# Adding the squares of two norms on VectorE before TensorE sums over partitions

## The chip, the cores and the metric

The kernel runs on all 8 cores of one Trainium2 chip, one launch. Each core has a TensorE (matmul; "PE" in the profile, its weight loads "PEld"), a VectorE ("DVE"), a ScalarE ("ACT"), a GpSimd ("POOL") and a SyncE ("SP") that issues the DMAs. The metric is the device time of the slowest core in microseconds (us). Four cores work on each of the two sequences, and no core talks to another: in layer 0 every core computes its whole sequence of 512 tokens, in layer 1 the part that belongs to its own 128 tokens.

## The reference

A trunk of two layers over x of 512 tokens by 1024 features:

```
for l in range(2):
    h = rms_norm(x, norm_attn[l]) @ w_in[l]
    ... attention heads and gated-delta heads ...
    x = x + concat(y_mla, y_gdn) @ w_out[l]
    hn = rms_norm(x, norm_ffn[l])
    x = x + (silu(hn @ w_gate[l]) * (hn @ w_up[l])) @ w_down[l]
return rms_norm(x, norm_final)
```

Here rms_norm(x, g) is x * rsqrt(mean(x*x over the 1024 features) + 1e-6) * g. The change concerns two of these norms: layer 0's norm_ffn and layer 1's norm_attn.

## The kernel before, in words

x lies in SBUF as X, features on the partitions: 8 feature tiles (KD = 8) of 128 partitions x 512 tokens. A product with a weight matrix runs over tiles of 128 output features. For each, the weights of one block (128 x 1024, for the down projection three blocks of 1024, 896 and 896 columns) are loaded by SP into Wraw, rounded on ScalarE into Whi (split_w, L613), and the rest goes into Wlo on GpSimd (low_w, L1041). TensorE then does three matmuls for each of the 128x128 pieces (L1750 to L1752): high by high, low by high, high by low. There are two slots of weights, j = 0 and 1, and two PSUM banks for results. Every engine has its own queue of instructions, in the order of its block of the program; the engines meet at semaphores alone. So what stands in front of a waiting instruction has been done, and what stands behind it waits too.

After the output projection (8 tiles, four pairs) VectorE adds each result tile to X (residual, L1615), ScalarE squares the new tile of X into one of two slots of sq (L915), and TensorE multiplies sq by a 128x128 matrix of ones (sum_squares, L1714), which adds over the partitions; all eight feature tiles accumulate in PSUM bank 7. The two squares of a pair are summed after the next pair's matmuls; after the last pair the four squares 4 to 7 are left. Then ScalarE takes Ln and Exp of the sum (root, L574 and L577), which gives rstd, VectorE multiplies X by it (L1195), and the gate and up projections start.

After the down projection (8 tiles T0 to T7, each of 22 pieces of 128 in the contraction) the same is done for layer 1's first norm, in another order on ScalarE: within tile j it casts the tile's weight blocks r = 0, 1, 2, and then squares tile j - 2 of X (square, L569). The cast of r = 0 of tile j + 1 waits until TensorE has used the block r = 1 of tile j (semaphore down_part), and stands right behind the square. The semaphore sq_used counts the squares that have been read; square k waits until square k - 2 has been, since it goes into the same slot:

```
def square(inp, q0, k):
    e.wait_ge(sq_used, q0 + (k + 1 + (k == 0)))
    e.activation(sq[:, k % 2, :], inp, ACT.Square).then_inc(sq_ready, 1)
```

sq_used starts at 2 (SP raises it at the top), so a square k >= 1 needs k - 1 reads of its own norm. For this norm L966 then casts two weight blocks of layer 1 ahead of root. Its VectorE multiply is L1172. The other norms (layer 0's first, and those of layer 1 behind its first) are not touched.

Of the kernel before, what the change touches and what calls it, by code (L numbers as in the profile page):

```python
# [8 lines left out]
ALU = mybir.AluOpType  # L9
# [5 lines left out]
KD = D // P  # L15
# [22 lines left out]
W_IN, W_Q, W_KV, W_OUT, W_GU, W_DOWN = 20, 2, 2, KD, 2 * NF, 3 * KD  # L38
# [44 lines left out]
N_FFN, SUMS = 1, 2  # L83
Q_FFN, SQUARES = KD, 2 * KD
# [107 lines left out]
def build(nc, xT, w_in, w_q, w_kv, w_out, w_gu, w_down, w_out1, w_gu1, w_down1, par, gains, gain_out, const, own_c, out):  # L192
    _, at = constants()
    with ExitStack() as ctx:
# [29 lines left out]
        sq = take("sq", [P, 2, S])  # L224
        rstd = take("rstd", [P, S])
# [110 lines left out]
        def c(name, rows=slice(0, P)):  # L336
            a, n = at[name]
            return C[rows, a:a + n]
# [55 lines left out]
        ss_bank = bank[7]  # L394

        def sem(name):
# [18 lines left out]
        sq_ready, sq_used, ln_ready, rstd_ready = (  # L415
            sem("sq_ready"), sem("sq_used"), sem("ln_ready"), sem("rstd_ready"))
# [52 lines left out]
        def wait_x(e, it, half):  # L469
            for b in range(2):  # L470
                e.wait_ge(tile_free[b], it * (TILES // 2) + (half * (T_GU // 2) + 1))
# [694 lines left out]
        def _(e):  # L1166
# [10 lines left out]
            for L in range(DEPTH):  # L1177
                it, last_layer = L, L == LAST
                n0, l0, t0 = it * SUMS, it * SPLITS, it * TILES
# [370 lines left out]
                for n in range(NCH):  # L1550
                    st, buf = it * NCH + n, n % 2
                    if n:

                        for d in range(2):
                            g, q = gdn[d], gs[d]
# [9 lines left out]
                    if n + 1 < NCH:  # L1565
                        for d in range(2):
                            g, q = gdn[d], gs[d]
# [16 lines left out]
                    elif n >= NCH // 2:  # L1584
                        for d in range(2):
                            q = gs[d]
# [24 lines left out]
                def residual(t, b, k):  # L1611

                    e.wait_ge(tile_ready, t0 + t + 1)
                    xt = X[:, k, :]
                    e.tensor_tensor(xt, xt, bank[b][:, :], ALU.add).then_inc(tile_free[b], 1)  # L1615

                e.wait_ge(x_loaded, 16)
                for half in range(KD // 2):
                    i = half * 2
                    for j in range(2):  # L1620
                        residual(i + (T_OUT + j), j, i + j)
                wait_x(e, it, 1)
                for k in range(KD):
                    normalise(X[:, k, :], PAR[:, C_NF + k:C_NF + k + 1], N_FFN, L_FFN + k)
# [9 lines left out]

                for j in range(KD):
                    residual(T_DOWN + j, j % 2, j)
                for k in range(KD):
                    normalise_attn(X[:, k, :], GAIN[:, L + 1, k:k + 1], n0 + SUMS, l0 + SPLITS, k)

# [61 lines left out]
        def _(e):  # L1701
# [8 lines left out]
            def sum_squares(ones, n_idx, q_idx, k, slot, first, last):  # L1710
                e.wait_ge(sq_ready, q_idx + (k + 1))
                if first:
                    e.wait_ge(ln_ready, n_idx + 1)
                e.matmul(ss_bank[:, :], ones, sq[:, slot, :], start=first, stop=last).then_inc(sq_used, 1)  # L1714
# [23 lines left out]
            for L in range(DEPTH):  # L1738
# [445 lines left out]
                dense_both(B_OUT, T_OUT, 4, L_Y - 4)  # L2184
                dense_pair(1, B_OUT, T_OUT)

                def ffn_sums(i, first=False, last=False):
                    for j in range(2):
                        sum_squares(c("ones"), n0 + N_FFN, q0, i * 2 + (Q_FFN + j), j, first and j == 0, last and j == 1)

                ffn_sums(0, first=True)
                for i in range(2, W_OUT // 2):
                    dense_pair(i, B_OUT, T_OUT)
                    ffn_sums(i - 1)
                ffn_sums(W_OUT // 2 - 1, last=True)
                dense_both(B_GU, T_GU, 0, L_FFN)
                for f in range(1, NF):
                    dense_pair(f, B_GU, T_GU)
# [10 lines left out]
                            mm.then_inc(tile_ready if r == 2 else down_part, 1)  # L2209
                            k0 += nk  # L2210

                def attn_sums(i):
                    for k in range(2 * i, 2 * i + 2):
                        sum_squares(c("ones"), n0 + SUMS, q0 + SQUARES, k, k % 2, k == 0, k == KD - 1)

                down_pair(0)
                for i in range(1, KD // 2):
                    down_pair(i)
                    attn_sums(i - 1)
                attn_sums(KD // 2 - 1)  # L2220


            l0, b0 = LAST * SPLITS, LAST * BLOCKS
# [113 lines left out]
```

## Time and profile before

| what | value |
|---|---|
| runs of the kernel (3) | 1366.21, 1458.4, 1471.68 us; median 1458.4 us |
| profiled execution, span of the slowest core (core 6) | 1344.6 us |
| spans of the eight cores | 1341.9 to 1344.6 us |
| lowest run less that span | 21.6 us |
| TensorE busy | 1173.2 us, 87% |
| VectorE / ScalarE / GpSimd busy | 570.4 / 561.2 / 436.1 us |
| the two projections with the changed norms | about 436 to 486 us and 738 to 871 us of the span |

The page gives the span of the profiled execution, first to last instruction, and no time of its own beside it. The lowest of the runs is 1366.21 us, 21.6 us above the span; it is taken as that execution's own time. The three runs lie 105 us apart though they are the same program.

How to read it: "busy" is time with an instruction in progress. A line of the timeline has the start, the length, the engine, the line of the kernel, the operation with output and inputs, how many were merged, and in brackets the idle time before it and who ended that. Each 32-bit matmul with ones stands in the profile as two records, so "x4" of L1714 is two such matmuls.

### The profile page before, as it was taken

The numbers are of one execution on the slowest core, as the hardware profiler recorded it, in microseconds if no ns is written. First come the engines' busy times: TensorE is split into PE (matmuls) and PEld (weight loads), VectorE is DVE, ScalarE is ACT, GpSimd is POOL, SyncE is SP. The second block draws the span as 40 slices with busy tenths as digits, with TensorE's granted clock in tenths as the row PEclk, the third lists the DMA queues.
The fourth block names the chain that finished last, engine by engine and source line by source line (L and its number), as shares of the span: only waits on it lengthen the run. The fifth ranks groups of instructions, "written<-read, shape, count | busy, mean of one in ns | idle before, by whom it ended". The sixth has DMA issues, their size and how long they took to land.

```text
span 1344.6 us, 20907 instructions; the slowest of 8 cores (1341.9 to 1344.6 us)
## 1 busy us (share of the span) xinstructions
PE 1173.2 (87%) x8912; PEld 894.9 (67%) x8912; DVE 570.4 (42%) x867; ACT 561.2 (42%) x808; POOL 436.1 (32%) x281
## 2 busy tenths in 40 slices
PE   2899787799998989999999999879969867987987
PEld 1676664334786757888888877657859436866765
DVE  0446989645123120000000000065799760427976
ACT  3685437355113243322223122356634513127766
POOL 2543326100310455555555433354434101300000
PEclk9999899899999989999999999989975778998999
DMA  4111211000030212222333232211222001136995
GB/s 147 48 64 63 63 56 40 1 2 1 2 96 2 74 52 91 97 94 95 95 102 97 86 103 86 76 62 48 80 63 64 0 0 48 39 92 203 323 322 168
DMA packets 31853, 109.09 MB, mean 81 GB/s; under 512 B 3728, under 2 KB 3856, under 8 KB 31760
## 3 DMA queue, kind: packets, MB, share of 16 engines
q1 hardware_dynamic: 31760, 107.74, 25.2%
q8 instruction: 71, 1.16, 0.4%
q14 instruction: 22, 0.18, 0.1%
HBM read 107.20 MB, written 0.52 MB: 80 GB/s over the span
## 4 chain that ended last, share of the span: by engine, by line
PE 67%; DVE 16%; ACT 7%; issue 4%; DMA 3%; POOL 2%; SPq 0%; DVEq 0%; ACTq 0%
PE banks L1750 13%; PE banks L1752 13%; PE banks L1751 13%; PE banks L1837 6%; PE banks L1708 5%; PE banks L1977 2%; DVE TT L1341 2%; DVE INV_A L1306 2%; PE banks L2126 2%; PE banks L1721 2%; PE banks L1992 2%; PE banks L1722 2%; PE banks L1723 2%; DMA RAW<-w_gu 2%; PE banks L1714 1%
## 5 line engine op out<-in xcount | busy, mean ns | idle before, releaser
L1041 POOL TENSOR_TENSOR Wlo<-Wraw,Whi 128x1024 fp32r<-128x1024 f32 (+2 forms) x120 | 278.6, 2323 | 407.1 <-ACT Whi L613 407.1
L1750 PE MATMUL banks<-H_hi,Whi 128*128 128x512 f32 x656 | 270.5, 412 | 48.2 <-POOL H_lo L1027 18.7
L613 ACT ACTIVATE Whi<-Wraw 128x1024 fp32r<-128x1024 f32 (+2 forms) x120 | 123.3, 1029 | 370.6 <-PE banks L1752 370.3
L1751 PE MATMUL banks<-H_lo,Whi 128*128 128x512 f32 x656 | 262.6, 400 | 0.0
L1752 PE MATMUL banks<-H_hi,Wlo 128*128 128x512 f32 x656 | 261.9, 399 | 0.0
L1750 PEld LDWEIGHTS banks<-H_hi,Whi 128*128 128x128 f32 x656 | 127.5, 194 | 86.3 <-issue 38.3
L1751 PEld LDWEIGHTS banks<-H_lo,Whi 128*128 128x128 f32 x656 | 128.0, 195 | 27.8 <-issue 2.2
L1752 PEld LDWEIGHTS banks<-H_hi,Wlo 128*128 128x128 f32 x656 | 127.5, 194 | 27.9
L1632 DVE TENSOR_TENSOR tmp<-SG,banks 128x512 f32<-128x512 f32 x22 | 15.1, 688 | 221.9 <-PE banks L1752 214.9
L1708 PE MATMUL banks<-C 128*128 128x128 f32 (+1 forms) x354 | 86.4, 345 | 1.3 <-DVE rest L1563 0.9
L1615 DVE TENSOR_TENSOR X<-X,banks 128x512 f32<-128x512 f32 x16 | 11.0, 688 | 159.8 <-PE banks L1752 159.8
L1750 PE MATMUL banks<-A_hi,Whi 128*128 128x512 f32 x176 | 70.3, 399 | 0.0
L1752 PE MATMUL banks<-A_hi,Wlo 128*128 128x512 f32 x176 | 69.5, 395 | 0.0
L1751 PE MATMUL banks<-A_lo,Whi 128*128 128x512 f32 x176 | 69.5, 395 | 0.0
L1708 PEld LDWEIGHTS banks<-C 128*128 128x128 f32 x354 | 52.3, 193 | 18.7 <-issue 8.4
L1096 POOL MEMSET st<- 128x256 f32 x4 | 1.1, 312 | 157.0 <-PE banks L2054 78.9
L1184 DVE TENSOR_TENSOR Wlo<-RAW,Whi 128x1024 fp32r<-128x1024 f32 x38 | 46.1, 1228 | 10.8 <-ACT Whi L606 10.7
L893 ACT ACTIVATE vn<-banks 128x256 f32<-128x256 f32 x32 | 12.3, 384 | 88.8 <-PE banks L1837 88.8
L1184 DVE TENSOR_TENSOR W2lo<-RAW,W2hi 128x1024 fp32r<-128x1024 f32 x36 | 43.9, 1224 | 9.7 <-ACT W2hi L606 8.2
L606 ACT ACTIVATE Whi<-RAW 128x1024 fp32r<-128x1024 f32 x38 | 40.0, 1059 | 12.4 <-PE banks L1723 7.4
L606 ACT ACTIVATE W2hi<-RAW 128x1024 fp32r<-128x1024 f32 x36 | 38.0, 1060 | 12.4 <-PE banks L1723 7.0
L1047 POOL TENSOR_TENSOR H_lo<-tmp,H_hi 128x512 fp32r<-128x512 f32 (+1 forms) x16 | 17.4, 1107 | 73.6 <-ACT H_hi L621 73.5
(275 smaller groups left out, 2162.8 us busy)
## 6 DMA issues: line engine op xcount, KB each, us to landing
Wraw<-w_gu SPq DMA_DIRECT2D x44, 512.0 KB, 3.5
RAW<-w_gu SPq DMA_DIRECT2D x44, 512.0 KB, 8.9
Wraw<-w_in SPq DMA_DIRECT2D x40, 512.0 KB, 3.5
RAW<-w_down SPq DMA_DIRECT2D x22, 512.0 KB, 9.8
Wraw<-w_down SPq DMA_DIRECT2D x16, 448.0 KB, 3.2
Wraw<-w_out SPq DMA_DIRECT2D x8, 512.0 KB, 3.8
Wraw<-w_down SPq DMA_DIRECT2D x8, 512.0 KB, 3.4
RAW<-w_out SPq DMA_DIRECT2D x8, 512.0 KB, 7.7
```

The lines of the kernel that those rows point to most:

```text
L606: e.activation(WHI[i % AHEAD], RAW1[i % RAW_SLOTS][:, :], ACT.Copy).then_inc(w_hi, 1)
L613: e.activation(Whi[:, slot, 0:width], Wraw[:, slot, 0:width], ACT.Copy).then_inc(w_hi, 1)
L1041: e.tensor_tensor(Wlo[:, slot, 0:width], Wraw[:, slot, 0:width], Whi[:, slot, 0:width].bitcast(F32), ALU.subtract).then_inc(w_lo, 1)
L1184: e.tensor_tensor(WLO[i % AHEAD], RAW1[i % RAW_SLOTS][:, :], WHI[i % AHEAD].bitcast(F32), ALU.subtract)\
L1306: e.transpose(dst, KK[rows, d, :, cols_of(b)].rearrange("p u i -> p i u")).then_inc(inv_step, 1)
L1341: e.transpose(dst.rearrange("p u i -> p i u"), own).then_inc(tt_ready, 1)
L1708: e.matmul(dst, c("ones"), c("ones") if dst.shape[-1] == P else c("rope"), start=True, stop=True)
L1721: e.matmul(dst, act[0], w[0][:, at_c], start=first, stop=False)
L1750: e.matmul(out_, w[0], a[0], start=first, stop=False)
L1751: e.matmul(out_, w[0], a[1], start=False, stop=False)
L1752: return e.matmul(out_, w[1], a[0], start=False, stop=last)
L1837: mm = e.matmul(dst[rows, q], lhs[rows, q], rhs[rows, q], start=True, stop=True)
```

## The change

For the two norms, VectorE now adds the squares of feature tiles 0 to 6 in rstd (unused at that time), and TensorE multiplies by ones twice: once the sum, once the last square. The adds stand in VectorE's queue behind the residuals: after the output projection behind each pair's second residual (squares of the pair before), after the down projection behind residual j (square j - 3).

```diff
@@ VectorE
+                def add_square(q, k):
+
+                    e.wait_ge(sq_ready, q + k + 1)
+                    if k == 1:
+                        e.tensor_tensor(rstd[:, :], sq[:, 0, :], sq[:, 1, :], ALU.add).then_inc(sq_used, 2)
+                    elif k:
+                        e.wait_ge(sq_used, q + k + 2)
+                        e.tensor_tensor(rstd[:, :], rstd[:, :], sq[:, k % 2, :], ALU.add).then_inc(sq_used, 1)
+
+                q0 = it * SQUARES
                 for half in range(KD // 2):
                     i = half * 2
                     for j in range(2):
                         residual(i + (T_OUT + j), j, i + j)
+                    for k in range(i - 2, i) if half else ():
+                        add_square(q0 + Q_FFN, k)
+                add_square(q0 + Q_FFN, KD - 2)
...
                 for j in range(KD):
                     residual(T_DOWN + j, j % 2, j)
+                    if j >= 3:
+                        add_square(q0 + SQUARES, j - 3)
+                for k in range(KD - 3, KD - 1):
+                    add_square(q0 + SQUARES, k)
@@ TensorE
-                def ffn_sums(i, first=False, last=False):
-                    for j in range(2):
-                        sum_squares(c("ones"), n0 + N_FFN, q0, i * 2 + (Q_FFN + j), j, first and j == 0, last and j == 1)
-
-                ffn_sums(0, first=True)
+                def all_squares(n_idx, q_idx):
+
+                    e.wait_ge(sq_used, q_idx + KD + 1)
+                    e.wait_ge(ln_ready, n_idx + 1)
+                    e.matmul(ss_bank[:, :], c("ones"), rstd[:, :], start=True, stop=False)
+                    sum_squares(c("ones"), n_idx, q_idx, KD - 1, 1, False, True)
+
                 for i in range(2, W_OUT // 2):
                     dense_pair(i, B_OUT, T_OUT)
-                    ffn_sums(i - 1)
-                ffn_sums(W_OUT // 2 - 1, last=True)
+                all_squares(n0 + N_FFN, q0 + Q_FFN)
...
-                down_pair(0)
-                for i in range(1, KD // 2):
+                for i in range(KD // 2):
                     down_pair(i)
-                    attn_sums(i - 1)
-                attn_sums(KD // 2 - 1)
+                all_squares(n0 + SUMS, q0 + SQUARES)
```

In VectorE's queue, from the last residuals of the down projection to the norm of layer 1 (L1632 and L1645 are the multiply after the gate and up projections, before and now):

```order
-L1632 TENSOR_TENSOR tmp<-SG,banks 128x512 [waits lo_ready,tile_free0,tile_ready] x22
-L1615 TENSOR_TENSOR X<-X,banks 128x512 [waits tile_ready] x8
+L1645 TENSOR_TENSOR tmp<-SG,banks 128x512 [waits lo_ready,tile_free0,tile_ready] x22
+L1615 TENSOR_TENSOR X<-X,banks 128x512 [waits tile_ready] x4
+L1615 TENSOR_TENSOR X<-X,banks 128x512 [waits tile_ready,sq_ready]
+L1622 TENSOR_TENSOR rstd<-sq 128x512 [waits sq_ready]
+L1615 TENSOR_TENSOR X<-X,banks 128x512 [waits tile_ready]
+L1625 TENSOR_TENSOR rstd<-rstd,sq 128x512 [waits sq_used,sq_ready]
+L1615 TENSOR_TENSOR X<-X,banks 128x512 [waits tile_ready]
+L1625 TENSOR_TENSOR rstd<-rstd,sq 128x512 [waits sq_used,sq_ready]
+L1615 TENSOR_TENSOR X<-X,banks 128x512 [waits tile_ready]
+L1625 TENSOR_TENSOR rstd<-rstd,sq 128x512 [waits sq_used,sq_ready] x3
```

Eight residuals in a row have become residuals with adds between them: the first add (squares 0 and 1) stands behind the fifth residual, that of tile T4.

In ScalarE's queue, which is the same before and now, from the second block of tile T4 to the second block of T5 (sq_used is raised by TensorE before, by VectorE now):

```order
L613 ACTIVATE Whi<-Wraw 128x896 [waits tile_ready,w_loaded1]
L613 ACTIVATE Whi<-Wraw 128x896 [waits down_part_used,w_loaded0]
L569 ACTIVATE sq<-X 128x512 [waits sq_used,tile_free0]
L613 ACTIVATE Whi<-Wraw 128x1024 [waits down_part_used,w_loaded1]
L613 ACTIVATE Whi<-Wraw 128x896 [waits tile_ready,w_loaded0]
```

Nothing has moved: square 2 (L569) stands ahead of the cast of T5's first block (128x1024).

In TensorE's queue at the end of the output projection, before:

```order
L1750 MATMUL banks<-H_hi,Whi 128x512
L1751 MATMUL banks<-H_lo,Whi 128x512
L1752 MATMUL banks<-H_hi,Wlo 128x512
L1714 MATMUL banks<-sq,C 128x512 x4
L1750 MATMUL banks<-H_hi,Whi 128x512
```

and now, where L1767 to L1769 are the same three matmuls:

```order
L1767 MATMUL banks<-H_hi,Whi 128x512
L1768 MATMUL banks<-H_lo,Whi 128x512
L1769 MATMUL banks<-H_hi,Wlo 128x512
L2208 MATMUL banks<-rstd,C 128x512
L1731 MATMUL banks<-sq,C 128x512
L1767 MATMUL banks<-H_hi,Whi 128x512
```

Four matmuls with ones at the end have become two, and the pairs of them between the projection's tiles are gone.

## Rows read from the trace of the kernel before

**Rows 1.** The page: span, and TensorE's busy time, share and instructions.

```profile
span 1344.6 us, 20907 instructions; the slowest of 8 cores (1341.9 to 1344.6 us)
PE 1173.2 (87%) x8912; PEld 894.9 (67%) x8912; DVE 570.4 (42%) x867; ACT 561.2 (42%) x808; POOL 436.1 (32%) x281
```

**Rows 2.** Chain that ended last, in order of time: start us, us, what.

```profile
457.27 1.72 PE banks L1714 x4
...
482.56 1.73 PE banks L1714 x4
...
799.84 1.72 PE banks L1714 x4
...
864.61 1.73 PE banks L1714 x4
```

**Rows 3.** Timeline of VectorE in the output projection: start us, us, what.

```profile
451.87 0.69 DVE L1615 TENSOR_TENSOR X<-X,banks 128x512 f32<-128x512 f32 x1 [6.67 <-PE banks L1752]
457.31 0.69 DVE L1615 TENSOR_TENSOR X<-X,banks 128x512 f32<-128x512 f32 x1 [4.75 <-PE banks L1752]
464.51 0.69 DVE L1615 TENSOR_TENSOR X<-X,banks 128x512 f32<-128x512 f32 x1 [6.52 <-PE banks L1752]
```

**Rows 4.** Timeline of VectorE, down projection: residuals of tiles T3 and T4.

```profile
799.88 0.69 DVE L1615 TENSOR_TENSOR X<-X,banks 128x512 f32<-128x512 f32 x1 [14.71 <-PE banks L1752]
816.92 0.69 DVE L1615 TENSOR_TENSOR X<-X,banks 128x512 f32<-128x512 f32 x1 [16.36 <-PE banks L1752]
```

**Rows 5.** Timeline of ScalarE, down projection, tile T4.

```profile
807.22 0.95 ACT L613 ACTIVATE Whi<-Wraw 128x896 fp32r<-128x896 f32 x1 [6.34 <-PE banks L1752]
808.08 0.62 ACT L569 ACTIVATE sq<-X 128x512 f32<-128x512 f32 x1
812.10 1.06 ACT L613 ACTIVATE Whi<-Wraw 128x1024 fp32r<-128x1024 f32 x1 [3.41 <-PE banks L1752]
816.98 0.95 ACT L613 ACTIVATE Whi<-Wraw 128x896 fp32r<-128x896 f32 x1 [3.82 <-PE banks L1752]
```

**Rows 6.** Timeline of GpSimd, the same stretch: the low part of T5's first block.

```profile
813.24 2.40 POOL L1041 TENSOR_TENSOR Wlo<-Wraw,Whi 128x1024 fp32r<-128x1024 f32 x1 [2.86 <-ACT Whi L613]
```

**Rows 7.** Timeline of a dense stretch of layer 1: TensorE after an idle time.

```profile
1303.36 0.66 PE L2244 MATMUL banks<-C,ACTT 128*128 128x128 f32 x2 [5.79 <-DVE A_lo L1668]
```

**Rows 8.** Stretches: busy time per engine, granted clock, DMA share, GB/s.

```profile
core 6: us, PE busy (x) PEld busy (x) DVE busy (x) ACT busy (x) POOL busy (x), PEclk, DMA share, GB/s
492.00:500.00 8.00, 7.14 (x16) 5.14 (x17) 5.08 (x5) 2.52 (x4) 5.42 (x5) 0.50 0.00 0
...
1303.00:1306.00 3.00, 2.64 (x8) 2.19 (x9) 0.97 (x3) 0.38 (x1) 0.00 (x0) 0.50 0.98 335
1306.00:1310.00 4.00, 4.00 (x18) 3.29 (x17) 2.17 (x2) 2.76 (x3) 0.00 (x0) 0.97 0.85 303
```

**Rows 9.** Timeline of ScalarE, end of the output projection.

```profile
482.66 1.06 ACT L613 ACTIVATE Whi<-Wraw 128x1024 fp32r<-128x1024 f32 x1 [4.38 <-PE banks L1752]
483.62 1.38 ACT L915 ACTIVATE sq<-X 128x512 f32<-128x512 f32 x2
...
486.32 0.69 ACT L574 ACTIVATE rstd<-banks,C 128x512 f32<-128x512 f32 x1
```

**Rows 10.** Timeline of GpSimd, the same stretch.

```profile
483.79 2.35 POOL L1041 TENSOR_TENSOR Wlo<-Wraw,Whi 128x1024 fp32r<-128x1024 f32 x1 [3.04 <-ACT Whi L613]
```

**Rows 11.** Timeline of VectorE and GpSimd, head outputs of layer 0, just before.

```profile
434.45 2.49 POOL L1047 TENSOR_TENSOR H_lo<-tmp,H_hi 128x512 fp32r<-128x512 f32 x2 [35.31 <-ACT H_hi L621]
435.82 1.68 DVE L1606 TENSOR_TENSOR tmp<-PRJ 128x512 f32<-128x512 f32 x1 [1.20 <-POOL H_lo L1047]
438.19 0.69 DVE L1606 TENSOR_TENSOR tmp<-PRJ 128x512 f32<-128x512 f32 x1
438.24 3.05 POOL L1047 TENSOR_TENSOR H_lo<-tmp,H_hi 128x512 fp32r<-128x512 f32 x2 [1.29 <-ACT H_hi L621]
```

**Rows 12.** The instructions of L1714: ns min/median/max, first and last start.

```profile
L1714 PE MATMUL banks<-sq,C x48: 590/592/1193, 16.0 to 867.6; 128*128 128x512 f32 x48
```

**Rows 13.** Timeline of ScalarE, end of the down projection.

```profile
866.42 0.63 ACT L569 ACTIVATE sq<-X 128x512 f32<-128x512 f32 x1 [0.23 <-PE banks L1714]
866.96 1.99 ACT L966 ACTIVATE Whi<-Wraw 128x1024 fp32r<-128x1024 f32 x2
...
870.26 0.69 ACT L574 ACTIVATE rstd<-banks,C 128x512 f32<-128x512 f32 x1
```

More of the change, by code:

```diff
@@ L2210, in down_pair @@
                             k0 += nk
-                def attn_sums(i):
-                    for k in range(2 * i, 2 * i + 2):
-                        sum_squares(c("ones"), n0 + SUMS, q0 + SQUARES, k, k % 2, k == 0, k == KD - 1)
-                down_pair(0)
-                for i in range(1, KD // 2):
+                for i in range(KD // 2):
                     down_pair(i)
-                    attn_sums(i - 1)
-                attn_sums(KD // 2 - 1)
+                all_squares(n0 + SUMS, q0 + SQUARES)
             l0, b0 = LAST * SPLITS, LAST * BLOCKS
```

## The prediction

> **What bounds the kernel now.** I read the page first: TensorE is busy 87% of the span of 1344.6 us [rows 1]. Next I read the chain of waits inside the two projections that the change touches. It runs through TensorE all the way, and the matmuls with ones are links of it: a pair of them (x4, since each stands as two records) takes 1.72 us at 457.27 and at 799.84 [rows 2], between tiles of the projection. The timeline of VectorE says the same from outside: residuals come 5.44 us apart within a pair of tiles (451.87 to 457.31) and 7.20 us apart across a pair of sums (457.31 to 464.51), 1.76 us more [rows 3]. So here TensorE's own work sets the time, and what is taken off it counts in full, as long as casts and low parts keep up. At the two ends (482.56 and 864.61) four such matmuls follow [rows 2], and a serial chain begins: square, sum, Ln, Exp, multiply. The trace was then read for who must free the two slots of squares.
>
> **Sums taken out of the stream.** After the output projection's second and third pair, and again after the down projection's second and third pair, two matmuls with ones go. That is 4 x 1.72 = 6.9 us off [rows 2]; all four stand where TensorE bounds.
>
> **A new wait in the down projection.** Square 2 needs one read of the squares 0 and 1. Before, TensorE read them after T3. Now the first read is the add of squares 0 and 1, which stands in VectorE's queue behind the residual of T4. ScalarE reaches square 2 in the middle of T4 (808.08 before), and T4 ends at 816.92 [rows 4, 5]. So ScalarE now waits there to the end of T4, and behind it stands the cast of T5's first block, which before ran at 812.10, in time for GpSimd's low part to end at 815.64 [rows 5, 6]. From the end of T4 TensorE now waits for a chain: residual 0.69 [rows 4], add 0.69 (the 128x512 add of two SBUF operands, undisturbed [rows 11]), square 0.62, cast start to GpSimd's start 813.24 - 812.10 = 1.14, low part 2.40 [rows 5, 6]. Sum 5.54, with hand-offs 5.6 us. Before, this wait was zero: 815.64 lies ahead of T4's end at 816.92 [rows 4]. It comes once: the first add frees two slots, the add of square 2 runs behind T5's residual, and square 4 asks for it only in T6; squares 5 and 3 have a tile in hand likewise. SP's queue is not held up: T5's first block lies in Wraw by then, as its cast could start at 812.10 [rows 5].
>
> **The clock after that wait.** The trace has no stall in this projection. The nearest is one in layer 1: 5.79 us idle, then a dense stream [rows 7]. The granted clock was 0.50 from 1303 to 1306 and 0.97 from 1306 on [rows 8]. Half speed (1.2 instead of 2.4 GHz) over the 2.9 us or so from 1303.36 loses about 1.4 us. Bounds: 0 if the clock holds, and 4 us if it stays low as long as from 492 to 500 [rows 8]. I take 1.4, as that row has the same length of idle and the same kind of stream behind it.
>
> **The end of the output projection.** Let the last tile end at 482.6 as before. VectorE does the residual until 483.3, then the add of square 4 until 484.0. GpSimd wants to start a low part of 2.35 us at 483.79 [rows 10]. Rows 11 show that the two engines do not overlap on such operands: an add of 0.69 took 1.68 when it began at 435.82, inside GpSimd's pair that ended at 436.94, and GpSimd's pair took 3.05 instead of 2.49 when it began at 438.24, inside an add. So GpSimd, already waiting, goes next, 484.0 to 486.3, and the add of square 5 ends at 487.0. Square 7 needs that slot: 487.1 to 487.7; the add of square 6 runs beside it, to 487.7. Then the two matmuls with ones. At full clock they end at 487.8 + 1.72 + 0.1 = 489.6, and Ln, which began at 486.32 [rows 9], is 3.3 us later. But TensorE has then been idle 5.2 us, close to the 5.79 of rows 7, and at half clock a pass takes 1193 ns instead of 592 [rows 12], so the pair takes 3.4: Ln is 5.0 us later. I take 5.0. Bounds: +1.0 if the add of square 5 gets in ahead of GpSimd (adds end at 485.4, matmuls at 487.3), +5.0 otherwise.
>
> The Trainium skill, SBUF — State Buffer, section "Who interferes with whom", says that a VectorE instruction with two SBUF inputs contends with a GpSimd instruction that reads SBUF, and that the one that issues first holds the port for the whole instruction. By the undisturbed row alone the whole sum would be 4.0 us lower than what I forecast; by that rule it is what I forecast, and it speaks against putting these adds beside the low parts.
>
> **The end of the down projection.** No low part runs there. Residual 864.65 to 865.34, add 4 to 866.03, add 5 to 866.72, so square 7 starts at 866.75, where before it started at 866.42 [rows 13]. The two casts behind it (1.99) and the table load push Ln by the same 0.3 us, from 870.26. The two matmuls run 867.5 to 869.3 at full clock, hidden beside the casts; at half clock they would end at 871.0 and cost 0.8. I take 0.3; bounds 0 and 0.8. The casts cover them: without the casts this end would look like the other.
>
> **Elsewhere nothing.** VectorE gets 12 adds (6 a norm) of 0.69 us, 8.3 us beside 570.4 busy [rows 1], in stretches where it mostly waits for TensorE [rows 3, 4]. In the output projection squares 2 to 5 wait for adds too, up to 5 us, but the next cast comes only one tile (5.44 us) later [rows 3], so that cover just holds; if it didn't, each miss would cost up to 1 us.
>
> **Sum.** -6.9 + 5.6 + 1.4 + 5.0 + 0.3 = +5.4 us. Against the profiled execution's own time of 1366.2 that is 1371.6. The median of the runs shown, 1458.4, lies 92.2 above that execution; since a median of runs is what will be compared, I put the change on it: 1458.4 + 5.4 = 1463.8, say 1464.
>
> **Rivals.**
> - *Adds get in ahead of GpSimd.* Everything as above, but the first end costs 1.0: +1.4, 1459.8. For it: VectorE's next add follows its predecessor at once. Against: rows 11, where whoever came later waited.
> - *The stall does not come.* If square 2 is free in time, terms two and three go: -6.9 + 5.0 + 0.3 = -1.6, or -5.6 with the cheap end: 1452.8 to 1456.8, faster than before. Against: the count of sq_used and the order of VectorE's queue.
> - *The stall comes at every tile from T5 on.* If the adds of squares 2 and 3 also came a tile too late for squares 4 and 5, T6 and T7 would wait 5.6 + 1.4 each: +5.4 + 14.0 = +19.4, 1477.8, slower. It decides from the point where an add stands behind the residual of the very tile in which its slot is asked for; by my count each has one tile in hand.
> - *Clock.* The low clock lasts 8 us after the stall instead of 2.9: +2.6 more, 1466.4.
>
> **Chances.** Forecast 0.45; adds first 0.2; no stall 0.13; stall at each tile 0.07; longer low clock 0.1; something not seen 0.05. The forecast's own range, with its bounds, is 1459 to 1469. A median that is set beside 1458.4 is of runs that themselves lie between 1366.21 and 1471.68, far wider than the cases; so the range goes from the lowest run with the fastest case (1366.2 - 5.6 = 1360) to the highest with the forecast (1471.7 + 5.4 = 1477, and 1478 holds the third rival on the median). What can be told from no change is 2%, 29 us. All the cases lie within it; the few hundredths outside it are for what I haven't seen: faster 0.03, within 0.94, slower 0.03.
>
> **What would show it.** In the profile of the changed kernel: no matmul with ones between tiles; residuals after a pair 5.4 us apart in the output projection. TensorE idle about 5.6 us before T5, released by GpSimd's Wlo, with ScalarE's square 2 waiting for VectorE, and granted clock 0.5 behind it; no such idle before T6 and T7. At the first end one add of about 3 us instead of 0.69, and passes with ones near 1.19 us. At the second end Ln about 0.3 us later after the last residual. Wrong would be: T5 without idle (my count of reads is off), or adds of 0.69 beside GpSimd (no exclusion).

## The result

The changed kernel took 1385.03 us in the median of 4 runs (1379.79 to 1387.44); one more run of the kernel before came beside them, 1368.76. The ratio is **1.0122, 95% interval 1.0091 to 1.0154**: slower, by less than 2%. The single runs of before scatter up to 1471.68 because in some executions the cores of a die are slowed; the ratios here leave such runs out, the medians don't.

In a later comparison with more runs the same pair gave **1.0052 (1.0002 to 1.0102)**. The two intervals just overlap. Much of what follows is about why these two ratios differ.

The page of the changed kernel, first its span and the busy times, then the granted clock in 40 slices of the span:

```profile
span 1383.1 us, 20884 instructions; the slowest of 8 cores (1368.6 to 1383.1 us)
...
PE 1214.4 (88%) x8888; PEld 923.6 (67%) x8888; DVE 584.0 (42%) x879; ACT 561.1 (41%) x808; POOL 436.0 (32%) x281
...
PEclk9898778778888998999999999988975788998999
```

and the clock line of the kernel before:

```profile
PEclk9999899899999989999999999989975778998999
```

TensorE has 24 records fewer than in [rows 1] and is busy 41 us longer. Twelve matmuls with ones are gone (two records each), so the extra time isn't from work. It shows in the clock line: slices 5 to 13 stand at 0.7 to 0.8, where before has 0.8 to 0.9. A row of stretches for each kernel puts a number on it (columns: stretch, length, busy time of the five engines, granted clock, DMA share, GB/s). The changed kernel (core 1, its slowest):

```profile
91.00:450.00 359.00, 334.33 (x3023) 222.26 (x3023) 199.58 (x336) 140.91 (x239) 81.86 (x66) 0.79 0.11 33
```

and before (core 6, its slowest):

```profile
91.00:420.00 329.00, 292.14 (x3026) 195.56 (x3024) 197.56 (x336) 139.82 (x236) 80.04 (x64) 0.96 0.12 36
```

Nearly the same TensorE instructions (3023 and 3026) take 30 us longer at a mean clock of 0.79 instead of 0.96. All of them lie ahead of the first changed instruction. On cores 2 to 7 only a part of the low clock lies there; they show it a second time in layer 1, behind the changed part. Core 2 of the same execution:

```profile
1161.00:1371.00 210.00, 189.69 (x1370) 156.35 (x1370) 123.37 (x158) 109.87 (x143) 14.63 (x22) 0.78 0.55 178
```

The prediction has no term for any of this, and experiment 1 takes it up.

**The changed stretches.** First the end of the output projection, timeline of VectorE (start, length, what, idle before and who ended it):

```profile
497.55 0.69 DVE L1615 TENSOR_TENSOR X<-X,banks 128x512 f32<-128x512 f32 x1 [4.75 <-PE banks L1769]
498.16 3.54 DVE L1625 TENSOR_TENSOR rstd<-rstd,sq 128x512 f32<-128x512 f32 x2
502.99 0.69 DVE L1615 TENSOR_TENSOR X<-X,banks 128x512 f32<-128x512 f32 x1 [1.29 <-PE banks L1769]
508.43 0.69 DVE L1615 TENSOR_TENSOR X<-X,banks 128x512 f32<-128x512 f32 x1 [4.75 <-PE banks L1769]
509.04 4.28 DVE L1625 TENSOR_TENSOR rstd<-rstd,sq 128x512 f32<-128x512 f32 x3
```

Residuals are now 5.44 us apart also from one pair to the next (497.55 to 502.99), where [rows 3] had 7.20: the sums are out of the stream. The adds cost more than 0.69 each: two take 3.54, three take 4.28. GpSimd and ScalarE in the same stretch:

```profile
509.63 2.35 POOL L1041 TENSOR_TENSOR Wlo<-Wraw,Whi 128x1024 fp32r<-128x1024 f32 x1 [3.04 <-ACT Whi L613]
```

```profile
509.82 0.63 ACT L915 ACTIVATE sq<-X 128x512 f32<-128x512 f32 x1 [0.27 <-DVE rstd L1625]
512.62 0.63 ACT L915 ACTIVATE sq<-X 128x512 f32<-128x512 f32 x1 [2.17 <-DVE rstd L1625]
...
517.01 0.69 ACT L574 ACTIVATE rstd<-banks,C 128x512 f32<-128x512 f32 x1 [2.46 <-PE banks L1731]
```

GpSimd's low part started at 509.63, in the last 0.1 us of the first add, and as far behind the last residual as before (1.20 us). The second add started 0.19 us after GpSimd did and took 2.69 us; its end, and with it square 7, came after the low part's end at 511.98. At the end of the down projection, where no low part runs, the three adds there take 2.28 us instead of 4.28:

```profile
899.91 2.28 DVE L1625 TENSOR_TENSOR rstd<-rstd,sq 128x512 f32<-128x512 f32 x3
```

Ln starts 8.58 us behind the last residual. Before, it was 3.72, from [rows 9] and this residual:

```profile
482.60 0.69 DVE L1615 TENSOR_TENSOR X<-X,banks 128x512 f32<-128x512 f32 x1 [4.75 <-PE banks L1752]
```

TensorE, now:

```profile
513.37 1.89 PE L2208 MATMUL banks<-rstd,C 128*128 128x512 f32 x2 [4.98 <-DVE rstd L1625]
515.06 1.91 PE L1731 MATMUL banks<-sq,C 128*128 128x512 f32 x2
522.74 0.77 PE L1767 MATMUL banks<-H_hi,Whi 128*128 128x512 f32 x1 [5.77 <-POOL H_lo L1047]
```

It idled 4.98 us and then did both matmuls with ones in 3.6 us, where [rows 2] has 1.72 for two.

Now tile T5 of the down projection, VectorE, ScalarE, GpSimd and TensorE:

```profile
845.94 0.69 DVE L1615 TENSOR_TENSOR X<-X,banks 128x512 f32<-128x512 f32 x1 [14.79 <-PE banks L1769]
846.54 0.69 DVE L1622 TENSOR_TENSOR rstd<-sq 128x512 f32<-128x512 f32 x1
868.63 0.69 DVE L1615 TENSOR_TENSOR X<-X,banks 128x512 f32<-128x512 f32 x1 [21.40 <-PE banks L1769]
```

```profile
836.12 0.95 ACT L613 ACTIVATE Whi<-Wraw 128x896 fp32r<-128x896 f32 x1 [4.65 <-PE banks L1769]
847.32 0.63 ACT L569 ACTIVATE sq<-X 128x512 f32<-128x512 f32 x1 [10.25 <-DVE rstd L1622]
847.86 1.88 ACT L613 ACTIVATE Whi<-Wraw 128x1024 fp32r<-128x1024 f32 x2
```

```profile
848.98 4.40 POOL L1041 TENSOR_TENSOR Wlo<-Wraw,Whi 128x1024 fp32r<-128x1024 f32 x2 [9.71 <-ACT Whi L613]
```

```profile
851.42 0.76 PE L1767 MATMUL banks<-A_hi,Whi 128*128 128x512 f32 x1 [5.58 <-issue]
```

This is the forecast stall link by link: square 2 waited 10.25 us for the add that stands behind T4's residual (845.94); cast, low part and T5's first matmul follow. The reader should note the last bracket. The profile puts the 5.58 us down to "issue", no engine at all; who was really waited for must be read from ScalarE's and GpSimd's rows. The stretch behind it ran at half clock, as in [rows 8]:

```profile
848.00:855.00 7.00, 3.58 (x9) 2.85 (x10) 0.00 (x0) 1.74 (x2) 4.40 (x2) 0.51 0.32 76
```

### The profile page after: what moved, and what is told of

Same layout as the page of the kernel before. It is cut to its first block, busy times and chain, and to the rows that moved or that the text cites. A ratio compares the mean times of both kernels' runs of the same rounds, so it can differ in the third digit from the quotient of the medians.

```text
span 1383.1 us, 20884 instructions; the slowest of 8 cores (1368.6 to 1383.1 us)
## 1 busy us (share of the span) xinstructions
PE 1214.4 (88%) x8888; PEld 923.6 (67%) x8888; DVE 584.0 (42%) x879; ACT 561.1 (41%) x808; POOL 436.0 (32%) x281
## 4 chain that ended last, share of the span: by engine, by line
PE 71%; DVE 15%; ACT 6%; issue 4%; DMA 3%; POOL 1%; SPq 0%; DVEq 0%; ACTq 0%
PE banks L1767 14%; PE banks L1768 13%; PE banks L1769 13%; PE banks L1854 5%; PE banks L1725 5%; PE banks L1994 2%; PE banks L2009 2%; PE banks L2143 2%; PE banks L1738 2%; PE banks L1740 2%; DVE INV_A L1306 2%; PE banks L1739 2%; DVE TT L1341 2%; DMA RAW<-w_gu 1%; DVE banks L1325 1%
## 5 line engine op out<-in xcount | busy, mean ns | idle before, releaser
L1767 PE MATMUL banks<-H_hi,Whi 128*128 128x512 f32 x656 | 276.1, 421 | 40.9 <-POOL H_lo L1027 14.9
L1768 PE MATMUL banks<-H_lo,Whi 128*128 128x512 f32 x656 | 268.2, 409 | 0.0
L1769 PE MATMUL banks<-H_hi,Wlo 128*128 128x512 f32 x656 | 267.5, 408 | 0.0
L1767 PEld LDWEIGHTS banks<-H_hi,Whi 128*128 128x128 f32 x656 | 131.3, 200 | 80.5 <-issue 34.3
L1768 PEld LDWEIGHTS banks<-H_lo,Whi 128*128 128x128 f32 x656 | 131.9, 201 | 28.8 <-issue 2.4
L1769 PEld LDWEIGHTS banks<-H_hi,Wlo 128*128 128x128 f32 x656 | 131.2, 200 | 28.7
L1645 DVE TENSOR_TENSOR tmp<-SG,banks 128x512 f32<-128x512 f32 x22 | 15.1, 688 | 221.8 <-PE banks L1769 214.9
L1725 PE MATMUL banks<-C 128*128 128x128 f32 (+1 forms) x354 | 93.1, 367 | 1.1 <-DVE rest L1563 0.9
L1767 PE MATMUL banks<-A_hi,Whi 128*128 128x512 f32 x176 | 70.3, 400 | 5.6 <-issue 5.6
L1769 PE MATMUL banks<-A_hi,Wlo 128*128 128x512 f32 x176 | 70.0, 398 | 0.0
L1725 PEld LDWEIGHTS banks<-C 128*128 128x128 f32 x354 | 56.4, 208 | 19.7 <-issue 8.9
L1994 PE MATMUL banks<-KH,QH 128*128 128x512 f32 x64 | 41.6, 740 | 1.7 <-ACT PEXP L826 1.7
L1767 PEld LDWEIGHTS banks<-A_hi,Whi 128*128 128x128 f32 x176 | 33.5, 190 | 13.9 <-issue 6.0
```

The source lines that it names most:

```text
L1725: e.matmul(dst, c("ones"), c("ones") if dst.shape[-1] == P else c("rope"), start=True, stop=True)
L1767: e.matmul(out_, w[0], a[0], start=first, stop=False)
L1768: e.matmul(out_, w[0], a[1], start=False, stop=False)
L1769: return e.matmul(out_, w[1], a[0], start=False, stop=last)
L1994: e.matmul(bank[2 + j % 2][:, :], QH[:, hp * 2 + odd, j * P:(j + 1) * P], KH[:, hp * 2 + odd, :], start=True, stop=True).then_inc(sc_ready, 1)
```

## The experiments

Each is timed beside the kernel before on the same chip, in three sessions, each on another chip. Two measures are used besides the ratio. **Stretches**, in us, are read from the timelines as means over the cores of one profile that never show a clock of 0.81: *out* from the first to the last residual of the output projection, *end 1* from there to the first gate-up matmul, *down* and *end 2* likewise (to layer 1's first matmul). Most of them repeat from core to core within 0.1 us. Where TensorE idles longer and its clock falls, they don't: *end 1* then spreads by 0.2 to 0.3 us (in e4 and e5 by 1.0 and 1.1), *down* with its wait before T5 by 0.2 to 0.6, *end 2* by up to 0.4 (e5: 0.6). In e8, which has the same adds but no long idle time at end 1, that stretch repeats within 0.01 us. **Quiet cores** are those of all timed runs with a mean clock of at least 0.925 (before) or 0.918 (the others, whose extra idle lowers the mean); their spans scatter with a deviation of 2.3 to 3.7 us. Before had 1343.6 (92 cores), 1343.9 (133) and 1344.2 (164) in the three sessions.

| kernel | ratio (95%) | quiet cores | out | end 1 | down | end 2 | sum against before |
|---|---|---|---|---|---|---|---|
| before | | 1343.6 to 1344.2 | 40.07 | 9.45 | 110.97 | 11.18 | |
| a1 before, copy | 0.998 (0.9933 to 1.0028) | 1343.8 | 40.06 | 9.45 | 110.97 | 11.17 | 0.0 |
| a2 changed | too few runs | 1352.4 | 36.54 | 14.39 | 115.07 | 11.97 | +6.3 |
| a3 changed | 1.0052 (1.0002 to 1.0102) | 1352.0 | 36.54 | 14.28 | 115.11 | 11.95 | +6.2 |
| e1 down adds earlier | 0.9928 (0.9895 to 0.9962) | 1340.7 | 36.53 | 14.37 | 107.80 | 10.79 | -2.2 |
| e2 output projection alone | 0.9965 (0.9915 to 1.0016) | 1344.1 | 36.53 | 14.34 | 110.97 | 11.18 | +1.4 |
| e3 down projection alone | 0.9986 (0.9948 to 1.0024) | 1346.9 | 40.08 | 9.45 | 115.56 | 11.58 | +5.0 |
| e4 out adds earlier | 1.0038 (0.9991 to 1.0084) | 1348.0 | 36.53 | 13.38 | 115.44 | 11.60 | +5.3 |
| e5 both earlier | 1.0003 (0.9941 to 1.0065) | 1340.9 | 36.54 | 13.32 | 107.81 | 10.94 | -3.1 |
| e6 three sums | 0.9915 (0.9870 to 0.9961) | 1338.3 | 36.54 | 9.44 | 107.81 | 10.78 | -7.1 |
| e6b three sums again | 0.9942 (0.9899 to 0.9985) | 1338.4 | 36.55 | 9.45 | 107.80 | 10.79 | -7.1 |
| e7 squares earlier | 0.9992 (0.9935 to 1.0049) | 1345.1 | 36.55 | 8.68 | 115.45 | 10.79 | -0.2 |
| e8 clock kept | 1.0000 (0.9952 to 1.0048) | 1347.9 | 36.53 | 12.70 | 115.73 | 11.60 | +4.9 |

### 1. Is the 0.81 clock the change's doing? (a1, a2, a3)

a1 is the kernel before, unchanged; a2 and a3 are the changed kernel, unchanged. No diff.

> The kernel before, unchanged, timed beside itself. In the profile of the changed kernel the granted clock stood at 0.8125 for 263 to 341 us of layer 0, nearly all ahead of the first changed instruction; in the profile of before it was never there. Theory A (the 0.8125 is a state of the chip and has nothing to do with the change): this copy shows 0.8125 in its profile or in some of its runs (mean clock 0.88 to 0.90 instead of 0.93), and its runs spread by some 10 to 15 us over 1366. Theory B (the change brings it): the copy keeps 0.93 in every run, ratio 1.000 within 0.002.

> The changed kernel again, on the same chip as the copy of before. Theory A: ratio to before 1.004 to 1.006 where both have the same clock ahead of the changed part, that is 6 to 8 us; the two changed stretches differ from before by -3.6 (output projection), +4.6 (its end), +4 to +5 (down projection), +0.7 (its end). Theory B: ratio near 1.012 again and mean clock 0.88 to 0.90 in every run, with the copy of before at 0.93.

The copy of before shows it too. Spans and mean clocks of its cores:

```profile
core 0: 1372.5 us, clock 0.898
core 1: 1372.8 us, clock 0.898
core 2: 1345.1 us, clock 0.932
core 3: 1342.9 us, clock 0.934
core 4: 1366.5 us, clock 0.911
core 5: 1366.9 us, clock 0.914
core 6: 1342.8 us, clock 0.932
core 7: 1340.5 us, clock 0.934
```

Cores come in pairs here: 0 and 1, and 4 and 5, are 24 to 30 us behind the rest of their own die. The low clock comes in stretches of about 160 us: cores 0 and 1 have two of them (from 55 and from 462 us), cores 4 and 5 one (from 514 us). A dense stretch of the gate and up projections of the same execution, core 4 and then core 6 (columns as above):

```profile
520.00:670.00 150.00, 150.00 (x573) 124.69 (x572) 8.25 (x12) 37.47 (x48) 72.10 (x36) 0.81 0.27 83
```

```profile
520.00:670.00 150.00, 150.00 (x664) 124.24 (x663) 8.94 (x13) 43.07 (x56) 84.63 (x42) 1.00 0.31 96
```

At 0.81 the core gets through 573 matmuls, at 1.00 through 664, with both busy throughout. The Trainium skill, TensorE: Matmul & The Clock Gate, section "Seeing it yourself", describes such a state, 13/16 of full speed from a limit on peak current; it says that the whole die is taken there. This case agrees on the level and not on the die: a1's cores 2 and 3 stayed at 0.932 while 0 and 1 had 0.898.

Theory A holds in its main part: the copy of before has it. The stretches of a2 differ from before by -3.5, +4.9, +4.1 and +0.8 us, near what was expected. And the changed kernel isn't hit more often: in the first session 22 of 48 cores of a2 were quiet, 92 of 200 of before (46% each); in the third 59 of 96 of a3, 164 of 280 of before (61% and 59%).

> The changed kernel a third time, in more rounds, for its cost apart from the 0.8125 clock. On cores that never show 0.8125 the runs so far gave spans of 1343.7 us before (92 and 133 of them) and 1352.4 changed (22). Theory (local cost of 6.3 us plus chance in layer 1): undisturbed cores 1350 to 1353, ratio 1.005 to 1.007. Rival (the change costs 12 us or more by itself, as the first comparison's 1.012 says): undisturbed cores above 1355 and ratio above 1.009.

The ratio came out at 1.0052, near what the local cost says (6.2 us of 1367 is 0.45%), and quiet cores at 1352.0, 7.8 us over before. The quiet cores put the rival with 12 us or more out; the ratio's interval, which reaches 1.0102 (14 us), doesn't by itself. Of the first comparison's 1.2%, some half or more is then put down to the 0.81 clock: in the profiled run of the changed kernel every core had a mean clock of 0.881 to 0.893, in the other three runs none was above 0.913, and before had two runs in the comparison. That this was chance is the reading that fits; that it was chance isn't shown, and what sets the 0.81 off, with the same program, stays open.

Quiet cores are 7.8 to 8.8 us over before, and the four stretches explain 6.2 to 6.3. The other 2 us lie in layer 1, from end 2 to the end: 471.7 and 472.4 us, against 469.8 and 468.4 in the two profiles of before. The experiments below have 466.5 to 471.4 there without a pattern that follows the edits, and their quiet cores lie between 2.0 us below (e3) and 1.8 us above (e6) what their stretches give. So whole spans, even of quiet cores, don't resolve 2 us here. I leave those 2 us open.

### 2. The stall before T5 (e1, e3)

e1 puts each add of the down projection one residual earlier.

```diff
-                    if j >= 3:
-                        add_square(q0 + SQUARES, j - 3)
-                for k in range(KD - 3, KD - 1):
-                    add_square(q0 + SQUARES, k)
+                    if j >= 2:
+                        add_square(q0 + SQUARES, j - 2)
+                add_square(q0 + SQUARES, KD - 2)
```

> Changed kernel, in the down projection the add of square j - 2 instead of j - 3 behind residual j; output projection as in the changed kernel. My theory: no idle before T5, first down residual to layer 1's first matmul about 118.8 us instead of 126.9 (before: 122.1); output projection 50.9 us as in the changed kernel. Together 2 us below before (ratio 0.9985). Rival (cause of the stall elsewhere): 126.9 us stays.

The stall is gone. Down and end 2 together are 118.6 us instead of 127.0. VectorE, where residuals are 15.40 apart now:

```profile
839.84 0.69 DVE L1615 TENSOR_TENSOR X<-X,banks 128x512 f32<-128x512 f32 x1 [14.04 <-PE banks L1768]
...
855.24 0.69 DVE L1615 TENSOR_TENSOR X<-X,banks 128x512 f32<-128x512 f32 x1 [14.11 <-PE banks L1768]
```

TensorE has no wait left in the whole projection. Ratio 0.9928, quiet cores 3.2 us below before; the stretches give -2.2. So one place earlier in VectorE's queue was worth 8.4 us (7.3 in the tiles, 1.2 at the end, where one add less is left), more than the 6.8 us of matmuls that the change took out of the stream. The interval of the ratio lies below what 2.2 us give (0.9984), so the ratio holds something besides; the quiet cores are the better measure here.

e3 has the change in the down projection alone (the output projection's sums are before's).

```diff
-                    for k in range(i - 2, i) if half else ():
-                        add_square(q0 + Q_FFN, k)
-                add_square(q0 + Q_FFN, KD - 2)
...
+                ffn_sums(0, first=True)
                 for i in range(2, W_OUT // 2):
                     dense_pair(i, B_OUT, T_OUT)
-                all_squares(n0 + N_FFN, q0 + Q_FFN)
+                    ffn_sums(i - 1)
+                ffn_sums(W_OUT // 2 - 1, last=True)
```

> The change in the down projection alone; the output projection sums on TensorE as before. Expected: first down residual to layer 1's first matmul 126 to 127 us against 122.1, with TensorE idle 5.6 us before T5; output projection 49.5 us as before; +4 to +5 us, ratio 1.0035.

Down 115.56 and end 2 11.58: 127.1, +5.0 against before; out and end 1 are before's within 0.01. TensorE's waits in that projection (who was waited for: total, times, longest):

```profile
PE banks L1764 <- issue: 5.6, 1, 5.6
```

The ratio of 0.9986 (0.9948 to 1.0024) can't tell +3.7 per mille from nothing; quiet cores are +3.0.

### 3. The output projection and its end (e2, e4, e8)

e2 has the change in the output projection alone: the same kind of edit the other way round, attn_sums and down_pair as before, the adds behind the down residuals gone.

```diff
-                    if j >= 3:
-                        add_square(q0 + SQUARES, j - 3)
-                for k in range(KD - 3, KD - 1):
-                    add_square(q0 + SQUARES, k)
...
-                all_squares(n0 + SUMS, q0 + SQUARES)
+                    attn_sums(i - 1)
+                attn_sums(KD // 2 - 1)
```

> The change in the output projection alone; the down projection sums on TensorE as before. Expected: first residual to first gate-up matmul 50.9 us against 49.5 before, down projection 122.1 as before; +1.4 us, ratio 1.001. If the change itself lowered the clock of layer 0 ahead of it, this would be seen here as 0.8125 in the profile with before at 1.0.

Out 36.53 and end 1 14.34, together 50.87 against 49.52: +1.4. The saving of 3.5 us in the stream is all given back at the end of it. Neither the ratio nor the quiet cores (+0.2) resolve it. No core showed 0.81 in this profile.

e4 puts the adds of the pair before ahead of the pair's second residual, so that one add is left at the end.

```diff
-                    for j in range(2):
-                        residual(i + (T_OUT + j), j, i + j)
+                    residual(i + T_OUT, 0, i)
                     for k in range(i - 2, i) if half else ():
                         add_square(q0 + Q_FFN, k)
+                    residual(i + (T_OUT + 1), 1, i + 1)
```

> Changed kernel, in the output projection the adds of the pair before stand ahead of the pair's second residual; down projection as in the changed kernel. Theory of exclusion (an add of two SBUF operands and GpSimd's low part go one after the other): one add is left at the end, it asks at about 1.75 us after the last residual's start and waits for the low part that runs from 1.19 to 3.54, so the matmuls with ones start at about 4.3 us and not 4.9: end 12 to 13.5 us instead of 14.3 (before 9.45). Rival (adds simply cost 0.69 each): the matmuls with ones start at 2.5 us, and the end takes 9.7.

End 1 is 13.38 (13.32 in e5), the theory's 12 to 13.5 and not the rival's 9.7. VectorE and GpSimd, core 4:

```profile
491.57 0.69 DVE L1615 TENSOR_TENSOR X<-X,banks 128x512 f32<-128x512 f32 x1 [1.30 <-PE banks L1769]
493.24 2.42 DVE L1625 TENSOR_TENSOR rstd<-rstd,sq 128x512 f32<-128x512 f32 x1 [0.98 <-ACT sq L915]
```

```profile
492.77 2.34 POOL L1041 TENSOR_TENSOR Wlo<-Wraw,Whi 128x1024 fp32r<-128x1024 f32 x1 [3.04 <-ACT Whi L613]
```

A single add takes 2.42 us here instead of 0.69. It began 0.47 us after GpSimd's low part and ended 0.55 us after it. Moving two of three adds away saves only 1.0 us, since the one left still meets GpSimd. The mean hides two values: 12.7 to 12.8 us on cores 0, 5 and 7 and 13.7 on the others. On core 0 the granted clock fell only within the matmuls with ones, after the first of them; on core 1, with the same idle time of 4.2 us, it had fallen before they began.

e8 is the changed kernel with five more matmuls of constants on TensorE while it waits; nothing reads them.

```diff
+                    e.wait_ge(ln_ready, n_idx + 1)
+                    for _ in range(5 if n_idx == n0 + N_FFN else 0):
+                        e.matmul(ss_bank[:, :], c("ones"), c("rope"), start=True, stop=True)
                     e.wait_ge(sq_used, q_idx + KD + 1)
-                    e.wait_ge(ln_ready, n_idx + 1)
                     e.matmul(ss_bank[:, :], c("ones"), rstd[:, :], start=True, stop=False)
```

> Changed kernel with five more 32-bit matmuls of constants on TensorE at the end of the output projection, while it waits for the adds; nothing reads them. They take some 4.3 us of an idle time of 5.0. Theory (of the 14.4 us from last residual to first gate-up matmul, 1.7 are the two matmuls with ones at half clock): they now run in 1.9 us and the stretch falls to 12.6. Rival (the clock has no part): 14.4 stays, or grows if the extra work is in the way.

End 1 falls from 14.28 to 12.70. TensorE:

```profile
483.18 1.13 PE L2210 MATMUL banks<-rstd,C 128*128 128x512 f32 x2 [0.69 <-DVE rstd L1625]
```

The two records of one matmul with ones take 1.13 us instead of 1.89, with an idle time of 0.69 instead of 4.98 before them, and the adds take as long as in the changed kernel. So of the 4.9 us by which end 1 grew, 1.6 to 1.7 are half clock after an idle time and 3.2 are the adds.

### 4. A version that keeps the gain (e5, e6, e6b)

e5 joins the edits of e1 and e4.

> Changed kernel, adds one place earlier: behind the down projection's residual j the add of square j - 2 (not j - 3), in the output projection the adds of the pair before stand ahead of the pair's second residual. My theory: square 2 no longer waits for T4's end, so T5 starts without idle (down projection 126.9 to about 118.8 us from its first residual to layer 1's first matmul), and the output projection's end is shorter by about 2.5 us because one add instead of three is left there, still behind GpSimd's low part (first residual to first gate-up matmul 50.9 to about 48.3). Sum about 10 us below the changed kernel, 3 us below before: ratio 0.997. Rival (the stall before T5 comes from something else, such as the loading of the blocks): the idle of 5.6 us stays, ratio above 1.002.

Stretches -3.1 us and quiet cores -2.7, down 107.81 without stall. The ratio of 1.0003 is too wide to see 3 us.

e6 starts from e5. VectorE adds squares 0 to 5, and TensorE multiplies by ones three times.

```diff
-                add_square(q0 + Q_FFN, KD - 2)
...
-                add_square(q0 + SQUARES, KD - 2)
...
-                    e.wait_ge(sq_used, q_idx + KD + 1)
+                    e.wait_ge(sq_used, q_idx + KD)
                     e.wait_ge(ln_ready, n_idx + 1)
                     e.matmul(ss_bank[:, :], c("ones"), rstd[:, :], start=True, stop=False)
+                    sum_squares(c("ones"), n_idx, q_idx, KD - 2, 0, False, False)
                     sum_squares(c("ones"), n_idx, q_idx, KD - 1, 1, False, True)
```

> As the one with adds earlier, but VectorE adds squares 0 to 5 only, and TensorE multiplies by ones three times: the sum, square 6, square 7. No add then stands at either end of a projection. My theory: the ends take what they took before (last residual to first matmul 9.45 and 11.17 us), the stream of the two projections is 6.9 us shorter: ratio 0.995, 7 us below before. Rival (the ends are longer through TensorE's clock, not through the adds): the first end stays above 12 us.

End 1 is before's 9.45 within 0.01, and the whole is -7.1 us by the stretches, as expected. One matmul with ones more at each end costs nothing. TensorE in e6b shows why: it multiplies the sum right behind the last tile, and waits 0.87 us for square 6 before it does the other two.

```profile
477.89 1.02 PE L2205 MATMUL banks<-rstd,C 128*128 128x512 f32 x2
479.78 1.98 PE L1728 MATMUL banks<-sq,C 128*128 128x512 f32 x4 [0.87 <-ACT sq L915]
```

Ratio 0.9915, quiet cores -5.3.

> Three matmuls with ones, adds one place earlier, again: local stretches shorter than before by 3.5 + 3.2 + 0.4 = 7.1 us; undisturbed cores 1336 to 1339 against 1343.7; ratio 0.994 to 0.997.

Ratio 0.9942 (0.9899 to 0.9985), quiet cores 1338.4 against 1344.2. Both times the interval lies below 1: this kernel beats before and the change. It is inside 2% all the same.

### 5. One step too far (e7)

e7 takes e6 and puts ScalarE's squares earlier: square i behind the cast that follows tile i, and in the down projection square j - 1 in tile j.

```diff
-                    for j in range(2):
                         e.wait_ge(tile_free[j], it * (TILES // 2) + (half + (T_OUT // 2 + 2)))
...
-                    if j >= 2:
-                        wait_tile_out(e, it, T_DOWN + j - 2)
-                        square(X[:, j - 2, :], q0 + SQUARES, j - 2)
+                    if j >= 1:
+                        wait_tile_out(e, it, T_DOWN + j - 1)
+                        square(X[:, j - 1, :], q0 + SQUARES, j - 1)
-                for k in range(KD - 2, KD):
+                for k in range(KD - 1, KD):
```

> As the one with three matmuls, and ScalarE squares one tile earlier too: in the output projection square i stands behind the cast that follows tile i, not behind both casts; in the down projection square j - 1 in tile j, not j - 2. One square is then left at each end. Theory (each end is the serial chain of ScalarE): last residual to next first matmul 9.44 to about 8.7 in the output projection, 10.8 to about 10.1 in the down projection, or 1.4 us below the three matmuls in all; undisturbed cores about 1336. Rival (the ends hang on TensorE): no difference.

End 1 is 8.68 against a forecast of 8.7. End 2 did not move (10.79, forecast 10.1); why is open. And I had overlooked the slot again: square 2 now stands in T3, and its slot comes free with the add behind T3's residual. The stall is back, one tile earlier:

```profile
796.99 0.69 DVE L1614 TENSOR_TENSOR X<-X,banks 128x512 f32<-128x512 f32 x1 [14.79 <-PE banks L1765]
797.59 0.68 DVE L1621 TENSOR_TENSOR rstd<-sq 128x512 f32<-128x512 f32 x1
820.15 0.69 DVE L1614 TENSOR_TENSOR X<-X,banks 128x512 f32<-128x512 f32 x1 [21.87 <-PE banks L1765]
```

```profile
798.65 0.63 ACT L569 ACTIVATE sq<-X 128x512 f32<-128x512 f32 x1 [10.52 <-DVE rstd L1621]
```

T3's and T4's residuals are 23.2 us apart, and square 2 waited 10.52 us. Down is 115.45, 7.6 more than e6. This was not meant as a test, but it is the plainest one: the stall follows the square and the add that must free its slot, not the tile T5.

## Why the prediction was right or wrong

**It was wrong in size.** It put the cost at 5.4 us and the time at 1464; the first comparison gave 1.0122, whose interval excludes both no change and the 0.4% of the sum. Two steps failed.

- *"Elsewhere nothing"* failed. It looked only at VectorE's load and at waits, and took the rest of the program to run as in the profile of before, where no core ever stood at 0.81. In the profile of the changed kernel all cores did, which cost some 30 us on core 1, ahead of the changed part; cores 2 to 7 had it in part there and in part in layer 1. a1 shows that before gets the same. I had one profile and three runs 105 us apart; this scatter should have warned me that the rest of the program isn't a constant. A smaller miss of this step is the 2 us in layer 1 that stay open.
- *The profiled execution's own time* was wrong. I took the lowest run, 1366.21, for it, 21.6 us over the span. In the changed kernel the profiled run has 1385.21 us with a span of 1383.1, and in a1 1375.01 with 1372.8: the two are some 2.2 us apart. So the profiled execution of before took about 1346.8 us, and 1366.21 was another one, more likely with the 0.81 clock in it. And to put the sum on the median of three such scattered runs gave 1464, 79 us above what was measured; one more run moved before's own median from 1458.4 to 1413.58. Only the range, wide for that reason, held the time. The narrower range of the forecast, 1459 to 1469, also doesn't follow from the bounds of its terms: they give -0.3 to +8.5, or 1458 to 1467.

**The terms of the sum**, against stretches of a2 and a3:

| term | forecast | measured |
|---|---|---|
| sums out of the output projection's stream | -3.4 | -3.5 (out) |
| sums out of the down projection's stream | -3.4 | -3.3 (T4 15.47 and T6 15.33 behind the tile before, 17.05 each before the change) |
| stall before T5 and clock behind it | +5.6 +1.4 = +7.0 | +7.4 (T5 22.7 against 15.35), idle 5.6 of it |
| end of the output projection | +5.0 | +4.9, of which clock 1.6 (e8) |
| end of the down projection | +0.3 | +0.8 |
| sum | +5.4 | +6.2 |

- *The stall* was right in place, links and size, and came once, as the count of reads said; e1 removes it. The clock term was mis-sized by a little: half clock in 848 to 855 cost about 1.8, not 1.4.
- *The end of the output projection* was right in size, and in that an add and GpSimd's low part exclude each other: 2.69 us for the second of three adds, 2.42 for e4's lone one, 0.69 each where no low part runs. By the Trainium skill, SBUF — State Buffer, section "Who interferes with whom", which the prediction cites, the one that issues first holds the port; the trace agrees, as each time the add that was slow had started after GpSimd. That GpSimd would be waiting for the first add to end isn't shown: it started as early as before and took no longer (2.35 us). The forecast had the low part 0.2 us later, and Ln 0.1.
- *The end of the down projection* was mis-sized. I took the two matmuls at full clock and named 0.8 for half clock; it was the latter. Timeline of TensorE and ScalarE there:

```profile
902.24 1.64 PE L2208 MATMUL banks<-rstd,C 128*128 128x512 f32 x2 [2.97 <-DVE rstd L1625]
903.68 1.91 PE L1731 MATMUL banks<-sq,C 128*128 128x512 f32 x2
```

```profile
905.63 0.69 ACT L574 ACTIVATE rstd<-banks,C 128x512 f32<-128x512 f32 x1 [0.32 <-PE banks L1731]
```

  An idle time of only 2.97 us, and the second matmul ran at half clock; Ln waited 0.32 for it, where the casts were to have covered it.
- *The rivals.* Adds ahead of GpSimd: out. No stall: out. A stall at each tile from T5: out (T6 and T7 came 15.33 and 15.35 behind the tile before). Its rule, though, an add behind the residual of the very tile in which its slot is asked for, is what e7 then met. A low clock of 8 us behind the stall: out, as the clock cost 1.8 us there and not 4.

## What to carry to other kernels

When the reader of a buffer moves to another engine, ask of each writer which instruction frees its slot now, where that stands in its queue, and what stands behind the writer in its own: one place in a queue outweighed here all the work that was taken out of the stream. Work that only overlaps the waits of a serial end is free: three matmuls at the end cost nothing, while one add more cost up to 4 us. And compare stretch by stretch on cores with the same clock; the whole span of a kernel on eight cores here moves by 20 to 30 us with nothing changed.

## What the runs showed of the hardware that I had not expected

- A granted clock of 0.81 in stretches of about 160 us (up to 340 us in all), in pairs of cores (in a1 4 and 5, while 6 of the same die had 1.00). In a dense stretch of 150 us 573 matmuls went through instead of 664, 14% fewer at a clock 19% lower.
- On the slowest core of the changed kernel TensorE's clock had fallen to half within matmuls that followed an idle time of 2.97 us (the one at 903.68 above took 1.91 us for its two records; in [rows 2] two whole matmuls take 1.72).
- An add of two SBUF operands that starts 0.2 us after a GpSimd subtract ends only after it: the second of two took 2.75 us instead of 0.69 (3.54 for both, from 498.16), and the GpSimd instruction was not lengthened.
